# A two-layer mixture-of-experts trunk on one core: the last expert's down product ahead of the third combination, and one output store issued by ScalarE

### Which function is being tuned?

```python
def _hier_moe(h, wg, bg, we, be, w_gate, w_up, w_down):
    ...
    comb = p_grp[:, None, None] * onehot_g[:, :, None] * w_e[:, None, :]
    y = jnp.zeros((b * S, d), jnp.float32)
    for g in range(MOE_GROUPS):          # 4 groups of 8 experts, D_FF = 256
        a = jnp.einsum('nd,edf->nef', xt, w_gate[g], preferred_element_type=jnp.float32)
        u = jnp.einsum('nd,edf->nef', xt, w_up[g], preferred_element_type=jnp.float32)
        act = jax.nn.silu(a) * u * comb[:, g, :, None]
        y = y + jnp.einsum('nef,efd->nd', act.astype(xt.dtype), w_down[g], preferred_element_type=jnp.float32)
    return y.reshape(b, S, d).astype(h.dtype)

def reference(x, ...):
    for layer in range(2):
        h = _rmsnorm(x, mix_norm[layer])
        x = x + mixer(h)                 # layer 0: two windowed attentions, layer 1: dense attention
        h = _rmsnorm(x, ffn_norm[layer])
        x = x + _hier_moe(h, ...)
    return x
```

### What was edited?

On TensorE, in the last batch of both layers, `down(3)` comes ahead of `combine(2)`. At the end of the kernel, the store of `xT[:, 4:6, :]` is no longer the third of SyncE's four; ScalarE issues it, after a wait for its own second copy. SyncE waits for all four stores, as before.

```diff
-            for i in range(4):
+            for i in (0, 1, 3):
                 sp.wait_ge((s_fin_a, s_fin_v)[i % 2], i // 2 + 1)
                 sp.dma_start(out_d[:, 2 * i:2 * i + 2, :], xT[:, 2 * i:2 * i + 2, :]).then_inc(s_done, 16)
             sp.wait_ge(s_done, 64)
...
                 combine(0)
                 down(2)
                 combine(1)
+                down(3)
                 combine(2)
-                down(3)
                 combine(3)
                 pe.sem_inc(main.out_ps, 2)
...
                     A.activation(xT[:, 2 * cp:2 * cp + 2, :].rearrange("p c t -> p (c t)"), bank(Y[cp]), ACT.Copy)\
                         .then_inc(s_fin_a, 1)
+                act.wait_ge(s_fin_a, 2)
+                act.dma_start(out_d[:, 4:6, :], xT[:, 4:6, :]).then_inc(s_done, 16)
```

### Where does the old version spend its time?

How to read it: one execution, slowest core, us unless ns; L and a number is a source line. 1 busy time by engine, 2 the same in 40 slices (tenths; PEclk the granted TensorE clock), 3 DMA queues, 4 the chain that set the end, 5 groups by cost and what they waited for, 6 DMA issues and landing times.

```text
span 639.0 us, 12022 instructions
## 1 busy us (share of the span) xinstructions
PE 571.4 (89%) x4984; PEld 410.2 (64%) x4984; DVE 215.8 (34%) x723; ACT 139.6 (22%) x359; POOL 6.1 (1%) x25
## 2 busy tenths in 40 slices
PE   8999999999999698676999999999999968868696
PEld 8888776885566365352768876788556636535273
DVE  4243446163232122020426687406323212202041
ACT  3143455231101000000131366613110100000011
POOL 0100000000000000000010000000000000000000
PEclk9999999999999989797999999999999998969799
DMA  8999946579999999999999992456999999999994
GB/s 327 422 419 420 419 143 232 222 275 349 422 419 421 417 421 419 421 420 422 419 417 419 419 421 112 196 198 267 346 421 420 421 418 419 419 422 421 421 421 193
DMA packets 36782, 233.60 MB, mean 366 GB/s; under 512 B 4080, under 2 KB 4208, under 8 KB 10608
## 3 DMA queue, kind: packets, MB, share of 16 engines
q1 hardware_dynamic: 34992, 227.49, 87.4%
q10 hardware_dynamic: 1728, 5.24, 2.2%
HBM read 231.67 MB, written 1.05 MB: 364 GB/s over the span
## 4 chain that ended last, share of the span: by engine, by line
PE 67%; DMA 20%; SPq 6%; DVE 4%; ACT 2%; issue 1%; DVEq 0%; ACTq 0%
PE banks L786 14%; PE banks L1056 12%; DMA xT<-in_moe_w_up 9%; DMA ring<-in_moe_w_down 9%; PE banks L872 7%; PE banks L1112 7%; SPq L653 5%; PE banks L1122 5%; PE banks L1035 4%; PE banks L832 2%; PE banks L849 2%; PE banks L860 2%; DMA ring<-in_ab_w_in 2%; PE banks L996 1%; PE banks L986 1%
## 5 line engine op out<-in xcount | busy, mean ns | idle before, releaser
L1056 PE MATMUL banks<-ring,desk 128*32 128x256 f32 x1472 | 111.8, 383 | 16.1 <-DMA xT<-in_moe_w_up 9.0
L786 PE MATMUL banks<-ring,hT 128*128 128x256 f32 x416 | 94.6, 382 | 0.1
L1056 PEld LDWEIGHTS banks<-ring,desk 128*32 128x32 f32 x1472 | 59.5, 110 | 46.6 <-issue 20.4
L786 PEld LDWEIGHTS banks<-ring,hT 128*128 128x128 f32 x416 | 77.3, 190 | 13.3 <-issue 3.6
L1112 PE MATMUL banks<-ring,desk 128*32 128x512 f32 x384 | 60.3, 691 | 21.7 <-DMA ring<-in_moe_w_down 10.2
L1035 PE MATMUL banks<-desk,hT 128*128 128x128 f32 x448 | 55.7, 285 | 10.4 <-issue 10.4
L1035 PEld LDWEIGHTS banks<-desk,hT 128*128 128x128 f32 x448 | 55.3, 202 | 11.8 <-issue 11.2
L872 PE MATMUL banks<-heads,ring 128*128 128x256 f32 x256 | 61.9, 387 | 0.1
L872 PEld LDWEIGHTS banks<-heads,ring 128*128 128x128 f32 x256 | 46.4, 190 | 12.6 <-issue 6.9
L1056 PE MATMUL banks<-shared,desk 128*32 128x256 f32 x288 | 53.9, 408 | 0.0
L1122 PEld LDWEIGHTS banks<-desk 128*128 128x128 f32 x224 | 41.4, 190 | 17.0 <-issue 11.9
(11 more groups left out here) (191 smaller groups left out, 655.6 us busy)
## 6 DMA issues: line engine op xcount, KB each, us to landing
ring<-in_moe_w_down SPq DMA_DIRECT2D x54, 1024.0 KB, 27.0
ring<-in_moe_w_gate SPq DMA_DIRECT2D x46, 1024.0 KB, 26.9
ring<-in_moe_w_up SPq DMA_DIRECT2D x46, 1024.0 KB, 26.9
shared<-in_moe_w_up SPq DMA_DIRECT2D x10, 1024.0 KB, 20.2
ring<-in_ab_w_in SPq DMA_DIRECT2D x8, 1024.0 KB, 18.7
shared<-in_moe_w_gate SPq DMA_DIRECT2D x8, 1024.0 KB, 15.0
xT<-in_moe_w_up SPq DMA_DIRECT2D x6, 1024.0 KB, 22.3
shared<-in_moe_w_down SPq DMA_DIRECT2D x6, 1024.0 KB, 26.3
```

The costliest lines, as they stand in the source:

```text
L786: ins = pe.matmul(bank2(SLAB_BANK[layer][s], NT)[:, t, :], hT[:, c, t * P:(t + 1) * P], w[:, c, :], start=(c == 0 and t == 0), stop=(c == ...
L1056: ins = pe.matmul(bank((4, 0)[stage])[j * SLOTS:(j + 1) * SLOTS, 0:DFF], gathered[:, c, j * SLOTS:(j + 1) * SLOTS], w[:, c, :], start=(c = ...
```

### How fast was the old version?

| what | before |
|---|---|
| time, median of 3 runs | 640.93 us |
| time, lowest and highest | 640.05 and 643.5 us |
| the profiled execution | span 639.0 us |
| mean granted TensorE clock | 0.969 |
| TensorE busy with matmuls | 571.4 us, 89% |
| VectorE busy | 215.8 us, 34% |
| ScalarE busy | 139.6 us, 22% |
| read from HBM, over the span | 231.67 MB, 364 GB/s |

### What was expected?

TensorE's order was taken to set the time at both places of the change. Gains of 0.5 (layer 1), 0.4 (layer 0) and 0.1 us (store) sum to 1.0 us off 640.93, giving 639.9 us, range 637.8 to 643.0.

### What happened to the run time?

New time over old: 0.998, so close to no change.

The changed kernel took 639.82 us (median of 22 runs, 638.31 to 642.9), beside 641.38 us for the kernel before (22 runs). The ratio is 0.998 with a 95% interval of 0.9971 to 0.9988: faster by 1.3 us, between 0.8 and 1.9 us. The ratio is not the quotient of the two medians, which stand 1.56 us apart here. Each timed run lies some 1.9 us above the span of its own trace (639.14 and 637.2 us after the change), so spans are compared with spans only.

The account below looks back on a forecast made before the run.

Parts of the forecast that it names:

- Layer 1's hole of 0.5 us goes whole: Layer 1's last batch: TensorE's wait for VectorE's 0.44 us copy is covered by the third combination, gaining 0.5 us.
- Layer 0's hole is worth 0.4 us, most of its 0.5: End of layer 0: the same 0.5 us hole closes, and 0.4 us lasts because layer 1's attention starts from that result.
- The last expert's weights are there, 0.6 us ahead of the new start: Layer 1's last batch: the last expert's transfer ends by about 629.6 us, the moved down product starts at about 630.2.
- The strong way to a slower time: Both layers: down product waits for a late transfer, third combination stuck, ScalarE's store lands last; 2 to 3 us lost, 642.5 us.
- The store is worth 0 to 0.3 us: Kernel's end: ScalarE takes one 0.44 us issue off SyncE, but DMA engines move stores without a gap; taken as 0.1 us.

### Why the predicted time was right, and which step missed

The main cause of the measured 1.3 us (0.8 to 1.9) is the fourth expert's down product going ahead of the third combination: TensorE no longer stands idle for 0.50 us in either layer while VectorE copies that product. Measured from the third down product to the next step behind the last combination, the old order took 5.67 to 5.78 us in six stretches of four traces and the new one 5.06 to 5.14 us in six stretches of four: 0.6 us for each layer, 1.2 us in all. (Two more stretches of the old order, in runs that added copies in the other layer, took 5.74 and, where the granted clock was low at its start, 5.94 us.) With the order alone and all stores on SyncE the kernel was 1.6 us faster (1.0 to 2.3); with the store moved to ScalarE alone it did not get faster (0.1 us faster to 1.5 us slower).

- **Layer 1's hole of 0.5 us goes whole.** Right in its mechanism, and somewhat small. The hole is 0.50 us; the stretch shrank from 5.72 to 5.14 us. Some 0.1 us comes on top: the last three combinations took 1.94 + 1.23 = 3.17 us with the pause ahead of the last one, and 1.07 + 2.02 = 3.09 us in the new order. With layer 1's order alone changed the kernel was 1.0 us faster (0.1 to 1.8).
- **Layer 0's hole is worth 0.4 us, most of its 0.5.** This term was set too low: the stretch shrank by 0.55 us (5.67 to 5.12), and no trace shows any of it lost later. With layer 0's order alone changed the kernel was 0.6 us faster, with an interval that holds zero (1.4 faster to 0.1 slower). A larger dose was clearer: nine copies instead of one at the end of layer 0 cost 7.5 us in the trace up to layer 1's first matmuls and 7.2 us (5.8 to 8.6) at the end of the kernel. Layer 1's expert stage is bound by transfers, but they do not run ahead of layer 0's end: the stream of weights stood still from 409 to 422 us for lack of free buffers, and in seven of the eight traces of all kernels it went on 91.65 to 91.67 us after the first step of layer 1, so in the trace after as much earlier as that step was (1.05 and 1.04 us).
- **The last expert's weights are there, 0.6 us ahead of the new start.** This step failed, at no cost. It took the landing (629.6 us) and the new start (630.2) from one trace of the kernel before and counted on the distance between them, which differs from execution to execution. In the trace after, the down product began at 629.11 us, 1.1 us earlier than that, and its second half had to wait for the transfer until 629.36, as the timeline's weight loads (PEld) show:

```profile
629.04 0.16 PEld L986 LDWEIGHTS banks<-ring,desk 128*32 128x32 f32 x8 [0.33 <-issue]
629.04 1.07 PE L986 MATMUL banks<-ring,desk 128*32 128x256 f32 x16
629.36 0.27 PEld L986 LDWEIGHTS banks<-ring,desk 128*32 128x32 f32 x8 [0.16 <-DMA ring<-in_moe_w_down]
```

  The weight loads run ahead of the matmuls, so 0.16 us of waiting (0.23 us in layer 0) disappeared under them: the product still took 1.00 us. Of the six new-order stretches three had such a wait, of 0.16 to 0.23 us, and three had none. The margin is nearly nothing in half of them. The strong way to a slower time, a late transfer with the third combination stuck behind it, was therefore closer than forecast, though no trace shows time lost to it. Whether some executions lose by it is open.
- **The store is worth 0 to 0.3 us.** Right at its lower end, no gain; the 0.1 us put into the sum is not there, and a small loss is not ruled out. SyncE's last issue starts 0.5 us earlier, but the DMA engines are already moving the earlier stores at 340 to 400 GB/s. (The 361 to 410 GB/s forecast for 635.25 to 638.25 us hold from 635.5 to 638.0; the slices at either end had 197 and 172.) From the first copy of the result to the end it was 5.01 us with the store alone, 5.07 us after the change and 5.05 us before. The Trainium skill says on this, in "DMA: Bandwidth & Descriptors", section "Issuing engines are not separate DMA queues", that transfers started by different engines run on the same 16 DMA engines, and that starting them from several saves only the time of issue. The trace agrees: SyncE's queue was done earlier by one issue of 0.44 us, and none of that reached the end of the kernel, since issue was not what the data waited for.
- **Sum and forecast.** 1.0 us forecast, 1.3 us (0.8 to 1.9) measured; the change stays within 0.5%, as forecast. That 639.9 us was forecast and 639.82 us measured is closer than the working deserves, and luck: the forecast started from a median of three runs, 640.93 us, where 22 runs gave 641.38, and took off 1.0 us, where the medians stand 1.56 us apart. The two errors, 0.45 and 0.56 us, cancel.

### What carries over to other kernels?

Where an in-order engine makes a piece, waits for another engine to copy it and uses the copy, look for independent work behind the wait and put it between; expect about the smaller of the hole and that work (here the hole, 0.50 us, which gave 0.55 and 0.58), and moving the producer ahead also moves its own inputs' deadline ahead. When the expected gain is below the scatter of single spans, compare a stretch bounded by two instructions on both sides of the edit, across several traces. Before moving a store's issue to a second engine, look whether the DMA engines stand idle between the stores: here they did not, and the move gained nothing. Whether time won early in a kernel survives a later stage that is bound by transfers is read from where the transfers last stood still, and what started them again.

### What did the runs show of the hardware?

One pause of 4.2 us on TensorE at the end of layer 0 cost about twice its added length: 3.7 us of added copies made the kernel 7.2 us slower (5.8 to 8.6), because the granted clock was 0.56 from 330 to 335 us and 0.50 from 335 to 340 us, against 1.00 in both with a pause of 0.5 us. The same pause at the end of layer 1, with one combination and the stores behind it, cost 4.2 us (3.1 to 5.3). "TensorE: Matmul & The Clock Gate" in the Trainium skill, section "Part 1: The HAM clock gate", says that the slower level is TensorE's default and activity lifts it; the trace agrees, with matmuls that took 7.14 us before and 10.06 us behind the long pause. In the kernel before, with its pauses of 0.50 us, the granted clock was 1.00 from 324 to 331 us and from 622 to 634 us, so this change gains nothing by the clock.
